# A one-core two-layer trunk with 32 routed experts per layer: routing from unnormed transposed rows, embedding products moved between later experts, half of the fourth down-weight loaded elsewhere

## The chip, the cores and the metric

The kernel runs on 1 core of one Trainium2 chip, in one launch, in float32. The metric is the device time of a run in microseconds (us); of several runs the median counts.

Engines are named as in the profile: PE is the matrix engine (PEld its weight loads), DVE the vector engine, ACT the scalar engine, POOL the GpSimd engine, SP the engine on whose queue nearly all transfers are issued, in program order. PSUM, the memory into which PE writes, has 8 banks of 128 x 512 floats; SBUF is the on-chip memory that holds weights and activations.

## The reference, cut to what matters

256 tokens of width 1024 pass two layers. A layer adds a mixer to the residual `h` (layer 0: a recurrent unit and sparse attention with one output projection; layer 1: retention), then a mixture of 32 experts, of which each token uses two of one group, then a gated embedding.

```python
for i in range(DEPTH):
    hn = rms_norm(h, mix_norm_g[i])
    ...                                       # mixer of layer i, with its output projection
    h = h + mix
    h = h + hier_moe(rms_norm(h, ffn_norm_g[i]), moe_w_group[i], moe_w_expert[i], moe_w_gate[i], moe_w_up[i], moe_w_down[i])
    e = rms_norm(p[i] @ ple_w_up[i], ple_norm_g[i])
    h = h + e * jax.nn.sigmoid(h @ ple_w_gate[i])

# in hier_moe: logits of 4 groups and 32 experts from the normed rows; the best group, its two best experts, their weights
for e in range(N_EXPERTS):
    hid = jax.nn.silu(xf @ w_gate[e]) * (xf @ w_up[e])
    out = out + combine[:, e:e + 1] * (hid @ w_down[e]).astype(jnp.float32)
```

## The kernel before, in words

The tokens are two tiles of 128. PE's work is a list of named jobs (`pe_jobs`); each job fills one PSUM bank by the table of `banks_of`, and a job waits until the job before it in its bank was emptied (`bank_free`) by the engine that reads it. Names end in tile and half: `out_10` is the output projection of layer 0 for tile 1, columns 0 to 511; `rout_10` the same of layer 1.

Weights pass through ten SBUF slots of 2 MB. An expert has three weights of 2 MB: gate, up and down. Before the experts of a layer begin, SP loads those of experts 0 to 2 into nine slots as these come free from the mixer's weights, the fourth gate into the tenth slot (`SPARE`), and half of the fourth up into `h` (`lent`), after ACT has copied `h` to the accumulators in PSUM (`seed`, semaphore `h_seeded`). From then on each load of SP waits until PE has read the weight that lay in its slot: the first such load is the other half of the fourth up (line 578), which waits for the gate and up products of expert 0 (line 896). The weights of expert e are loaded while experts e-3 to e-1 are computed. In the loop of SP an expert's loads go in the order up, down, next gate.

Between the mixer's output projection and expert 0 lies the routing. For each tile DVE adds the projection to `h` (line 1403, layer 1: line 1967); ACT sums the squares (line 1154); POOL takes the inverse root (line 1989); DVE norms the rows into `xn` (line 1386); PE transposes them in two halves (line 632); DVE and ACT copy the halves to `xT` with the gain (lines 1595 and 1271); PE multiplies with the router's weights (line 824). After both tiles DVE picks group and experts for both at once (lines 1604 to 1635, the last step gives `assign_ready`), PE counts (lines 855 to 858), DVE makes the ranks and the first picks, PE gathers the rows of expert 0 (line 866), DVE turns them and applies the gain (lines 1675 and 1677), and expert 0 begins (line 896).

The embedding product `p @ ple_w_up` (line 807) lies among these steps on PE, in four jobs `up{l}_{t}{half}`; ACT copies each and sums its squares (lines 1279 and 1280). Its 1 MB weight has a place of its own behind the ten slots, loaded before the experts; the gain `ple_norm_g` follows in two transfers of 256 KB (line 575), each of which reads 2 KB for every partition.

An expert on PE is: gate and up products (line 896), the gather for the next expert (866), the share turned (905), the down product (918), the combine into the accumulators (926).

## Time and profile before

| what | value |
|---|---|
| median of 3 runs | 1359.68 us (1355.57 to 1360.25) |
| profiled execution, span | 1357.9 us (the list of runs does not say which of them, if any, was profiled) |
| PE busy | 1071.7 us, 79% of the span |
| DVE, ACT, POOL busy | 389.8, 175.4 and 90.3 us |
| moved by DMA | 474.88 MB, mean 350 GB/s |
| chain that ended last | DMA 48%, PE 46%, DVE 2% |

The span is the time from the first to the last instruction; what a run's time holds beside it is not shown. The span lies 1.8 us below the median. Busy shares are means over very different stages: in the mixers DMA moves 110 to 330 GB/s, in the experts some 428.

### The profile page before, as it was taken

What the parts mean: (1) busy time and instruction counts of PE and PEld (TensorE: products, weight loads), DVE (VectorE), ACT (ScalarE), POOL (GpSimd) and SP (SyncE); (2) the same over time, 40 slices, a digit from 0 to 9 for tenths busy, and PEclk for the clock granted to TensorE, in tenths of its full rate; (3) what the DMA queues carried; (4) which work ended last, traced back from release to release, by engine and by line L of the source; (5) the groups of instructions that cost most, each with busy time, mean ns of one, the idle gap of its engine ahead of it and who ended that gap; (6) DMA issues with size and microseconds to landing.
All of it is one profiled execution on the core that took longest, in us unless ns stands there. A gap on an engine that the chain in (4) does not pass through costs nothing.

```text
span 1357.9 us, 26296 instructions
## 1 busy us (share of the span) xinstructions
PE 1071.7 (79%) x10978; PEld 636.9 (47%) x10978; DVE 389.8 (29%) x860; ACT 175.4 (13%) x422; POOL 90.3 (7%) x226
## 2 busy tenths in 40 slices
PE   6999988666677667679999999988667666766778
PEld 5885554333344334344588554545334333333333
DVE  1596323111112112112574544433111211211121
ACT  2225311000000000001121000221000000000000
POOL 0020011000000000000110100011000000000000
PEclk9999999888888888889999999999888888888889
DMA  9946599999999999999354235799999999999990
GB/s 361 327 194 259 223 401 425 429 429 429 428 429 428 430 428 430 428 410 330 139 179 145 110 124 239 284 393 427 427 428 429 428 429 428 430 428 429 429 413 38
DMA packets 57839, 474.88 MB, mean 350 GB/s; under 512 B 4056, under 2 KB 6104, under 8 KB 32192
## 3 DMA queue, kind: packets, MB, share of 16 engines
q1 hardware_dynamic: 56800, 470.32, 84.0%
q10 hardware_dynamic: 768, 2.57, 0.5%
q0 software_dynamic: 224, 1.31, 0.3%
q8 instruction: 35, 0.57, 0.2%
q14 instruction: 12, 0.10, 0.0%
HBM read 473.12 MB, written 3.16 MB: 351 GB/s over the span
## 4 chain that ended last, share of the span: by engine, by line
DMA 48%; PE 46%; DVE 2%; issue 2%; ACT 1%; SPq 1%; POOL 0%; DVEq 0%; ACTq 0%; POOLq 0%
DMA big<-in_moe_w_up_dram 48%; PE ps L896 10%; PE ps L679 8%; PE ps L651 7%; PE ps L1056 5%; PE ps L642 5%; PE ps L1118 2%; PE ps L632 2%; PE ps L918 1%; PE ps L807 1%; PE ps L926 1%; SPq L512 1%; PE ps L824 1%; DVE big L1687 0%; DMA h<-in_x_dram 0%
## 5 line engine op out<-in xcount | busy, mean ns | idle before, releaser
L896 PE MATMUL ps<-big 128*32 128x256 f32 x4064 | 324.1, 486 | 159.2 <-DMA big<-in_moe_w_up_dram 158.8
L896 PEld LDWEIGHTS ps<-big 128*32 128x32 f32 x4064 | 167.7, 138 | 310.4 <-issue 179.1
L1683 DVE SCALAR_TENSOR_TENSOR big<-big,ps 64x256 f32<-64x256 f32 x64 | 26.4, 413 | 683.7 <-ACT big L1303 683.7
L918 PE MATMUL ps<-big 128*32 128x256 f32 x2048 | 123.8, 382 | 58.1 <-DVE big L1692 58.1
L918 PEld LDWEIGHTS ps<-big 128*32 128x32 f32 x2048 | 59.8, 109 | 108.4 <-DVE big L1692 75.3
L926 PE MATMUL ps<-big 32*128 32x256 f32 x1024 | 73.3, 398 | 41.8 <-ACT big L1314 40.6
L651 PE MATMUL ps<-big,xT 128*128 128x512 f32 x224 | 98.1, 593 | 2.1 <-DVE xT L1392 1.3
L1303 ACT ACTIVATE big<-ps 64x256 f32<-64x256 f32 x64 | 24.1, 377 | 568.1 <-PE ps L896 568.1
L926 PEld LDWEIGHTS ps<-big 32*128 32x128 f32 x1024 | 49.5, 184 | 70.7 <-issue 70.7
L679 PE MATMUL ps<-big,xT 128*128 128x512 f32 x160 | 73.8, 620 | 1.5 <-ACT xT L1159 1.5
L642 PE MATMUL ps<-xT,big 128*128 128x256 f32 x320 | 69.9, 380 | 1.5 <-ACT xT L1165 1.5
L2016 POOL TENSOR_TENSOR big<-big,rk 128x64 f32<-128x64 f32 x64 | 18.8, 294 | 776.4 <-PE ps L905 747.0
L866 PE MATMUL ps<-xn,big 128*32 128x256 f32 x1056 | 69.3, 379 | 0.0
L651 PEld LDWEIGHTS ps<-big,xT 128*128 128x128 f32 x224 | 42.4, 190 | 51.8 <-issue 49.9
L642 PEld LDWEIGHTS ps<-xT,big 128*128 128x128 f32 x320 | 60.7, 190 | 11.5 <-issue 3.5
L679 PEld LDWEIGHTS ps<-big,xT 128*128 128x128 f32 x160 | 31.3, 199 | 40.3 <-issue 38.3
L866 PEld LDWEIGHTS ps<-xn,big 128*32 128x32 f32 x1056 | 34.9, 110 | 23.1 <-DVE rk L1645 1.5
L1314 ACT ACTIVATE big<-ps 128x256 f32<-128x256 f32 x64 | 24.5, 383 | 157.4 <-PE ps L918 157.4
L1056 PE MATMUL ps<-big 128*128 128x256 f32 x192 | 43.4, 379 | 0.0
L679 PE MATMUL ps<-big 128*128 128x512 f32 x96 | 41.8, 593 | 0.0
L905 PE MATMUL ps<-kept,big 128*32 128x128 f32 x1024 | 40.3, 273 | 0.0
L1056 PEld LDWEIGHTS ps<-big 128*128 128x128 f32 x192 | 36.5, 190 | 4.9
(236 smaller groups left out, 903.2 us busy)
## 6 DMA issues: line engine op xcount, KB each, us to landing
big<-in_moe_w_gate_dram SPq DMA_DIRECT2D x64, 2048.0 KB, 33.1
big<-in_moe_w_down_dram SPq DMA_DIRECT2D x62, 2048.0 KB, 38.9
big<-in_moe_w_up_dram SPq DMA_DIRECT2D x60, 2048.0 KB, 37.4
big<-in_od_w_in_dram SPq DMA_DIRECT2D x12, 2048.0 KB, 13.3
big<-in_ev_w_in_dram SPq DMA_DIRECT2D x6, 2048.0 KB, 21.4
big<-in_ple_w_gate_dram SPq DMA_DIRECT2D x8, 1024.0 KB, 19.0
big<-in_od_w_out_dram SPq DMA_DIRECT2D x4, 2048.0 KB, 7.9
big<-in_moe_w_up_dram SPq DMA_DIRECT2D x6, 1024.0 KB, 34.9
```

Of the source, the lines that this page charges most:

```text
L632: ins = nc.tensor.transpose(b[:, i * P:(i + 1) * P], src, ident)
L642: ins = nc.tensor.matmul(b[:, i * S:(i + 1) * S], w[:, k, m * P:(m + 1) * P], rhs[:, k, :], start=k == 0, stop=k == KD - 1)
L651: ins = nc.tensor.matmul(b, xT[:, k, t * P:(t + 1) * P], w[:, k, :], start=k == 0, stop=k == KD - 1)
L679: ins = nc.tensor.matmul(banks[job], lhs(k, t), w[:, kk, half * 512:(half + 1) * 512], start=k == 0, stop=k == kt - 1)
L866: ins = nc.tensor.matmul(ps[TOK * q:TOK * q + TOK, 4, 0:QD], pick[:, t, :], xn_t[:, t, q * QD:(q + 1) * QD], start=t == 0, stop=t == NT - 1)
L896: ins = nc.tensor.matmul(ps[TOK * i:TOK * i + TOK, 5, 0:2 * P].rearrange("p (b n) -> p b n", b=2), xe[:, k, :], (low if k < KD // 2 else w ...
L905: ins = nc.tensor.matmul(ps[TOK * q:TOK * q + TOK, 6, t * P:(t + 1) * P], share[:, t, :], ident, start=True, stop=True)
L918: ins = nc.tensor.matmul(ps[TOK * q:TOK * q + TOK, 7, 0:QD], hidT[:, k, :], wd[:, k, q * QD:(q + 1) * QD], start=k == 0, stop=k == KF - 1)
L926: ins = nc.tensor.matmul(ps[:, q, t * QD:(t + 1) * QD], shareT[TOK * q:TOK * q + TOK, t * P:(t + 1) * P], yb[TOK * q:TOK * q + TOK, :], st ...
L1056: ins = nc.tensor.matmul(b, lhs[:, k, :], rhs[:, k, :], start=k == 0 and len(i) == 1, stop=k == HALF - 1, skip_group_check=True)
L1118: ins = nc.tensor.matmul(b, lhs[:, k, :], rhs[:, k, :], start=k == 0 and fresh, stop=k == HALF - 1, skip_group_check=True)
L1683: ve.scalar_tensor_tensor(out=t2, in0=t2, scalar=1.0, in1=u2, op0=ALU.add, op1=ALU.mult).then_inc(gated_done, by)
```

## The change

The diff does five things.

1. **Routing.** PE transposes the rows of `h` itself, not yet normed, as soon as they are summed; the copies to `xT` are plain; POOL multiplies the router's weights with the gain once, early; the norm's factor is applied by DVE to the 36 logits of a token (line 1693). One tile (the first in `TILE_ORDER`: tile 0 in layer 0, tile 1 in layer 1) is transposed and routed, and its experts chosen, before the last quarter of the projection ends: PE does its steps between the two halves of that quarter. The choice by DVE is made tile by tile. DVE norms the rows of the second tile into `xn` after its choice, for the gather.
2. **Banks.** The four jobs of the projection always take banks 0 to 3 (`following` is raised to a multiple of 8 ahead of `out_00` and `rout_00`).
3. **Embedding products.** Their weight goes into `h` and their gain into the arena, both loaded within the stream of the experts, behind the gate of expert 7. PE makes the products of tile 0 ahead of expert 10 and of tile 1 ahead of expert 13, in the unused halves of banks 4 to 7, and waits for ACT to copy them. DVE scales them after both.
4. **Fourth down.** Its first half goes into `xT` once the second tile is routed (`lent_down`); only the other half follows in the slot of expert 0's down.
5. **Order of loads.** The fourth gate is issued ahead of the down of expert 2, and the slots of `rout2` and `rout3` have other releasing jobs, since `rout_10` is now the first of the last three products and `rout_01` the last.

```diff
+EMBEDDED = 10, 13
+TILE_ORDER = (0, 1), (1, 0)
...
         else:
+            if name in ("out_00", "rout_00"):
+                following += -following % BANKS
             b = following % BANKS
             following += 1
...
+        upw = h[:, :, :]
+        lent_down = xT2.rearrange("p (k n) -> p k n", k=KF // 2)
...
+                        if (e, kind) == (DEPTH - 1, DOWN):
+                            spare_gate(l)
                         if i == NSLOT - 1:
                             arena_free(l)
-                            plain(f"up{l}")
...
+                full(sync, f"route{l}_{TILE_ORDER[l][1]}")
+                sync.dma_start(lent_down, ed[l][:, DEPTH, 0:KF // 2, :]).then_inc(lent_down_landed, 16)
                 sync.wait_ge(h_seeded, QUARTERS * (l + 1))
+                sync.wait_ge(xn_ready, NT * (2 * l + 2))
                 sync.dma_start(lent, eu[l][:, LENT[1], 0:KD // 2, :]).then_inc(lent_landed, 16)
-                full(sync, f"up{l}_11")
-                for i in range(2):
-                    sync.dma_start(pleg[l][i], ple_norm_g[l:l + 1, i * BLK:(i + 1) * BLK].to_broadcast([P, BLK])).then_inc(
-                        pleg_loaded, 16)
                 expert_read(l, UP, 0)
...
                 expert_read(l, DOWN, 0)
-                expert(l, DOWN, DEPTH, 0)
+                sync.dma_start(held(EXPERT_SLOTS[l][0][DOWN], KF, D)[:, KF // 2:KF, :],
+                               ed[l][:, DEPTH, KF // 2:KF, :]).then_inc(weights_landed[0][DOWN], 16)
...
+                with sync.Fori(0, 1) as it:
+                    three_experts(it)
+                expert_read(l, UP, LENT[1])
+                sync.dma_start(upw, ple_w_up[l].rearrange("(k p) n -> p k n", p=P)).then_inc(up_landed, 16)
+                sync.dma_start(pleg, ple_norm_g[l:l + 1, :].to_broadcast([P, D])).then_inc(pleg_loaded, 16)
+                with sync.Fori(1, (LAST - EARLY) // DEPTH) as it:
+                    three_experts(it)
...
+            for t, half in ((0, 0), (0, 1), (1, 0)):
+                last_rows(t, half, range(4))
+            for c in range(2):
+                turn_rows(0, 0, c)
+            last_rows(1, 1, range(2))
+            for c in range(2):
+                taken(pe, f"ffnT0_0{c}")
+            route(0, 0, range(KD))
+            turn_rows(0, 1, 0)
+            last_rows(1, 1, range(2, 4))
...
+                second = TILE_ORDER[l][1]
+                taken(pe, f"ffnT{l}_{second}0")
+                route(l, second, range(4))
+                turn_rows(l, second, 1)
+                pe.wait_ge(half_turned, l + 1)
+                route(l, second, range(4, 6))
+                taken(pe, f"ffnT{l}_{second}1")
+                route(l, second, range(6, KD))
...
+                def embed(t):
+
+                    pe.wait_ge(up_landed, 16 * (l + 1))
+                    pe.wait_ge(pT_loaded, 16)
+                    for q in range(QUARTERS):
+                        for k in range(2):
+                            ins = nc.tensor.matmul(ps[:, 4 + q, QD:2 * QD], pT[:, l, k, t * P:(t + 1) * P],
+                                                   upw[:, k, q * QD:(q + 1) * QD], start=k == 0, stop=k == 1)
+                    ins.then_inc(embed_full, 1)
+                    pe.wait_ge(embed_taken, QUARTERS * (NT * l + t + 1))
...
+                def choose(t, done):
+
+                    full(dve, f"route{l}_{t}")
+                    emptied(f"route{l}_{t}", ve.tensor_scalar(lg[:, t, :], bank(f"route{l}_{t}")[:, 0:NG + NE],
+                                                              nrm[:, 2 + t:3 + t], float(D) ** 0.5, ALU.mult, ALU.mult))
...
+                turned(f, slice(0, 4), lambda ins: emptied(f"ffnT{l}_{f}0", ins))
+                inverse_root(f, 1)
+                dve.wait_ge(rstd_ready, NT * (2 * l + 1) + 1)
+                normal_rows(f)
+                choose(f, v)
+                add_row(f"{rows}_{s}1")
+                both_added(l, s)
+                turned(s, slice(4, 6), lambda ins: ins.then_inc(half_turned, 1))
+                turned(s, slice(6, 8), lambda ins: emptied(f"ffnT{l}_{s}1", ins))
+                inverse_root(s, 3, nrm[:, 4:5])
+                dve.wait_ge(rstd_ready, NT * (2 * l + 1) + 2)
+                choose(s, lambda ins: ins.then_inc(assign_ready, 1))
+                normal_rows(s)
```

**Place 1: PE, from the last attention logits of layer 0 into the first half of the output projection.** The logits are line 769 before and 811 after, the projection line 679 and 706. Before:

```order
L769 MATMUL ps<-big 128x256 [waits bank_free0]
L769 MATMUL ps<-big 128x256
L769 MATMUL ps<-big 128x256 [waits bank_free1]
L769 MATMUL ps<-big 128x256
L769 MATMUL ps<-big 128x256 [waits bank_free2]
L769 MATMUL ps<-big 128x256
L679 MATMUL ps<-big 128x512 [waits bank_free3,landed0,ya_ready]
```

After:

```order
L811 MATMUL ps<-big 128x256 [waits bank_free0]
L811 MATMUL ps<-big 128x256
L811 MATMUL ps<-big 128x256 [waits bank_free1]
L811 MATMUL ps<-big 128x256
L811 MATMUL ps<-big 128x256 [waits bank_free2]
L811 MATMUL ps<-big 128x256
L706 MATMUL ps<-big 128x512 [waits landed0,bank_free0,route_scaled,ya_ready]
```

The first job of the projection took bank 3, last used by the first logits of tile 0; now it takes bank 0, which held the second logits job of tile 1, and it waits for the router's weights with their gain.

**Place 2: PE, from the second half of the same projection to the last product of the router in layer 0.** Transposes are line 632 before and 659 after, the router 824 and 734, the embedding 807. Before:

```order
L679 MATMUL ps<-big,xT 128x512 x15
L632 MATMUL ps<-kept,xn 128x128 [waits xn_ready,landed10,bank_free4,pT_loaded,route_loaded]
...
L807 MATMUL ps<-big,pT 128x512 [waits bank_free1]
L807 MATMUL ps<-big,pT 128x512
L824 MATMUL ps<-wroute,xT 128x36 [waits bank_free6,bank_free7,bank_free4]
L824 MATMUL ps<-wroute,xT 128x36 x7
L632 MATMUL ps<-kept,xn 128x128 [waits bank_free0,xn_ready]
...
L824 MATMUL ps<-wroute,xT 128x36 [waits bank_free7,bank_free5,bank_free0]
```

After:

```order
L844 MATMUL ps<-big,xT 128x512 x11
L659 MATMUL ps<-kept,h 128x128 [waits bank_free4,bank_free0]
...
L844 MATMUL ps<-big,xT 128x512 x2
L734 MATMUL ps<-wroute,xT 128x36 [waits bank_free4,bank_free5]
L734 MATMUL ps<-wroute,xT 128x36 x7
L659 MATMUL ps<-kept,h 128x128 [waits bank_free6,bank_free2]
...
L844 MATMUL ps<-big,xT 128x512 x2
L734 MATMUL ps<-wroute,xT 128x36 [waits bank_free7,bank_free6]
L734 MATMUL ps<-wroute,xT 128x36 x3
L659 MATMUL ps<-kept,h 128x128 [waits bank_free5,bank_free3]
```

Three groups of transposes and the router of tile 0 now stand ahead of the projection's last two products; behind it stand eight router products and one group of transposes, and no embedding.

**Place 3: SP's queue, from the last loads ahead of the experts of layer 0 to the loop.** Before:

```order
L512 DMA big<-in_moe_w_down_dram 128x4096 [waits bank_full6]
L570 DMA big<-in_moe_w_gate_dram 128x4096 [waits bank_full2]
L572 DMA h<-in_moe_w_up_dram 128x2048 [waits h_seeded]
L575 DMA pT<-in_ple_norm_g_dram 128x512 [waits bank_full7]
L575 DMA big<-in_ple_norm_g_dram 128x512
L578 DMA big<-in_moe_w_up_dram 128x2048 [waits gu_full]
L512 DMA big<-in_moe_w_gate_dram 128x4096
L512 DMA big<-in_moe_w_down_dram 128x4096 [waits y_full]
```

After (the nine loads of one pass of the loop, up of expert 4 to gate of expert 7, are left out ahead of the embedding's):

```order
L549 DMA big<-in_moe_w_gate_dram 128x4096 [waits bank_full7]
L525 DMA big<-in_moe_w_down_dram 128x4096 [waits bank_full3]
L589 DMA xT<-in_moe_w_down_dram 128x2048 [waits bank_full7]
L592 DMA h<-in_moe_w_up_dram 128x2048 [waits xn_ready,h_seeded]
L594 DMA big<-in_moe_w_up_dram 128x2048 [waits gu_full]
L525 DMA big<-in_moe_w_gate_dram 128x4096
L598 DMA big<-in_moe_w_down_dram 128x2048 [waits y_full]
...
L614 DMA h<-in_ple_w_up_dram 128x2x1024 [waits gu_full]
L615 DMA big<-in_ple_norm_g_dram 128x1024
```

The embedding's weight and gain stand behind the experts' first loads instead of ahead of them, and two halves of the fourth down stand for one whole, the first of them ahead of the experts.

## Rows read from the trace of the kernel before

**Rows 1.** The page: the span, and GB/s in 40 equal slices of it.

```profile
span 1357.9 us, 26296 instructions
GB/s 361 327 194 259 223 401 425 429 429 429 428 429 428 430 428 430 428 410 330 139 179 145 110 124 239 284 393 427 427 428 429 428 429 428 430 428 429 429 413 38
```

**Rows 2.** The chain that ended last, layer 0 experts: start us, us, what.

```profile
212.87 27.93 DMA big<-in_moe_w_up_dram
```

**Rows 3.** Stretches: from:to, us, PE clock, DMA share, GB/s.

```profile
592.00:597.00 5.00, 1.00 1.01 409
602.00:610.00 8.00, 0.57 1.03 394
612.00:632.00 20.00, 1.00 1.05 387
180.00:590.00 410.00, 0.87 1.01 428
```

**Rows 4.** Transfers issued from 900 to 1300 us: count, KB, median us to landing.

```profile
big<-in_moe_w_up_dram SPq DMA_DIRECT2D x27, 2048.0 KB, 37.5
```

**Rows 5.** Timeline, layer 0, projection to the reloads: start us, us, engine, line, idle before.

```profile
139.51 14.00 PE L679 MATMUL ps<-big,xT 128*128 128x512 f32 x32
...
153.54 0.33 SPq L512 DMA_DIRECT2D big<-in_moe_w_down_dram  x1
...
165.51 0.20 DVE L1635 TENSOR_SCALAR assign<-rt 128x64 f32<-128x64 f32 x1
...
168.66 0.33 SPq L572 DMA_DIRECT2D h<-in_moe_w_up_dram  x1
...
173.66 0.33 SPq L578 DMA_DIRECT2D big<-in_moe_w_up_dram  x1
...
183.33 0.35 SPq L512 DMA_DIRECT2D big<-in_moe_w_up_dram  x1
```

**Rows 6.** Timeline, layer 1, the same places.

```profile
867.92 3.60 PE L1118 MATMUL ps<-big 128*128 128x512 f32 x8
...
883.54 0.20 DVE L1635 TENSOR_SCALAR assign<-rt 128x64 f32<-128x64 f32 x1
...
891.70 0.33 SPq L578 DMA_DIRECT2D big<-in_moe_w_up_dram  x1
```

**Rows 7.** Timeline, layer 0: single steps of the routing.

```profile
149.53 0.75 DVE L1386 TENSOR_SCALAR xn<-h,nrm 128x1024 f32<-128x1024 f32 x1 [0.66 <-POOL nrm L1989]
...
153.35 1.04 PE L632 MATMUL ps<-kept,xn 128*128 128x128 f32 x8
...
153.63 0.69 DVE L1403 TENSOR_TENSOR h<-h,ps 128x512 f32<-128x512 f32 x1 [2.75 <-PE ps L679]
...
156.68 1.95 PE L824 MATMUL ps<-wroute,xT 128*128 128x36 f32 x16 [0.58 <-issue]
...
162.79 0.20 DVE L1604 COPY lg<-ps 128x36 f32<-128x36 f32 x1 [2.87 <-PE ps L824]
...
163.29 0.36 DVE L1615 SCALAR_TENSOR_TENSOR r<-lg,r,kept 128x4 f32<-128x4 f32 x2
```

**Rows 8.** Timeline, layer 0: the last logits on PE, DVE's reading of those of tile 1.

```profile
113.60 4.07 PE L769 MATMUL ps<-big 64*128 64x128 f32 x32
...
117.34 2.48 DVE L1557 SCALAR_TENSOR_TENSOR big<-ps,big 128x512 f32<-128x512 f32 x4
```

**Rows 9.** Stretches that begin with an issue on an idle queue, columns of group 3.

```profile
153.54:164.00 10.46, 1.00 0.92 367
168.66:180.00 11.34, 1.00 0.87 312
871.54:898.00 26.46, 1.00 0.94 361
```

**Rows 10.** Timeline, layer 0: embedding products on PE, ACT's square.

```profile
162.59 2.82 PE L807 MATMUL ps<-big,pT 128*128 128x512 f32 x6
...
163.29 0.59 ACT L1280 ACTIVATE ps<-ps 128x512 f32<-128x512 f32 x1
```

More of the change, by code:

```diff
@@ L695, in gain_rows, with turn_rows, route @@
                 end(f"gain{l}", ins)
+            def turn_rows(l, t, c):
+                taken(pe, f"{('out', 'rout')[l]}_{t}{c}")
+                transposes(f"ffnT{l}_{t}{c}", [h[:, t, k * P:(k + 1) * P] for k in range(4 * c, 4 * c + 4)])
+            def route(l, t, ks):
+                name = f"route{l}_{t}"
+                b = bank(name) if ks[0] else begin(name)
+                for k in ks:
+                    ins = nc.tensor.matmul(b[:, 0:NG + NE], xT[:, k, t * P:(t + 1) * P], wroute[:, l, k, :],
+                                           start=k == 0, stop=k == KD - 1)
+                if ks[-1] == KD - 1:
+                    end(name, ins)
             xn_t = xn[:, :].rearrange("p (t d) -> p t d", t=NT)
@@ L795, in _, with last_rows @@
             gain_rows(0)
-            outs(lambda k, t: ybT[:, k - 4, t * P:(t + 1) * P], "out1", 4, 8)
+            out1 = slot(arrived("out1"), 4, D)
+            def last_rows(t, half, ks):
+                for kk in ks:
+                    ins = nc.tensor.matmul(bank(f"out_{t}{half}"), ybT[:, kk, t * P:(t + 1) * P],
+                                           out1[:, kk, half * 512:(half + 1) * 512], start=False, stop=kk == 3)
+                    if kk == 3:
+                        end(f"out_{t}{half}", ins)
+            for t, half in ((0, 0), (0, 1), (1, 0)):
[8 more added lines that the diff above has]
+            last_rows(1, 1, range(2, 4))
             for s in (gu_full, share_full, y_full):
@@ L1283, in seed, with square_sum, turned @@
-                def seed(q):
+                f, s = TILE_ORDER[l]
+                rows = ("out", "rout")[l]
+                def square_sum(t, cols, into):
+                    sc.activation(xn[:, t * D + cols.start:t * D + cols.stop], h[:, t, cols], ACT.Square,
+                                  accum_out=nrm[:, into:into + 1]).then_inc(ffn_sumsq_ready, 1)
+                def turned(t, c):
+                    copy_out(f"ffnT{l}_{t}{c}", xT[:, 4 * c:4 * c + 4, t * P:(t + 1) * P],
+                             bank(f"ffnT{l}_{t}{c}").rearrange("p (m s) -> p m s", m=4))
@@ L1285, in seed @@
+                for c in range(2):
+                    taken(act, f"{rows}_{f}{c}")
+                square_sum(f, slice(0, D), f)
+                turned(f, 1)
+                taken(act, f"{rows}_{s}0")
+                square_sum(s, slice(0, BLK), s)
+                turned(s, 0)
+                taken(act, f"{rows}_{s}1")
+                square_sum(s, slice(BLK, D), 4)
+                for q in range(QUARTERS):
+                    full(act, f"acc{l}_{q}")
                     sc.activation(ps[:, q, :].rearrange("p (t n) -> p t n", t=NT), h[:, :, q * QD:(q + 1) * QD],
@@ L1393, in scaled_half, with add_row, both_added @@
                                                bc(g[:, 0:4], 2, [P, 4, P]), ALU.mult))
-            def add_rows(name, norm=None):
-                for t in range(NT):
-                    for half in range(2):
-                        job = f"{name}_{t}{half}"
-                        hh = h[:, t, half * 512:(half + 1) * 512]
-                        full(dve, job)
-                        emptied(job, ve.tensor_tensor(hh, hh, bank(job), ALU.add))
-                        taken(dve, job)
-                    dve.sem_inc(h_ready, 1)
-                    if t == 0 and norm is not None:
-                        normalise(norm, 0)
+            def add_row(job):
+                t, half = int(job[-2]), int(job[-1])
+                hh = h[:, t, half * 512:(half + 1) * 512]
+                full(dve, job)
+                emptied(job, ve.tensor_tensor(hh, hh, bank(job), ALU.add))
+            def both_added(l, t):
+                for half in range(2):
+                    taken(dve, f"{('out', 'rout')[l]}_{t}{half}")
+                dve.sem_inc(h_ready, 1)
             for s in (xe_ready, gated_done, hid_done, hidT_ready):
@@ L1963, in _ @@
             dve.wait_ge(out_parts_used, 1)
-            emptied("rout_11", ve.tensor_tensor(h22, h22, bank("rout_11"), ALU.add))
-            for job, part in (("rout_00", h11), ("rout_01", h12), ("rout_10", h21)):
-                full(dve, job)
-                emptied(job, ve.tensor_tensor(part, part, bank(job), ALU.add))
-                taken(dve, job)
-                if job == "rout_01":
-                    dve.sem_inc(h_ready, 1)
-                    normalise(3, 0)
-            taken(dve, "rout_11")
-            dve.sem_inc(h_ready, 1)
+            add_row("rout_11")
+            add_row("rout_10")
+            both_added(1, 1)
+            add_row("rout_00")
             moe(1)
```

299 lines of the change are left out of this document (143 added, 156 removed).

## Prediction

> **What bounds the kernel now.** I read the page first. Its slices [rows 1] show two plateaus at about 428 GB/s, the experts of layers 0 and 1, and valleys of 110 to 330 GB/s, the mixers. The chain that ended last goes through PE in the mixers and, in the experts, through pieces like that of 27.93 us in which PE waits for an up weight [rows 2]. In the experts the queue has no gaps (DMA share 1.01 from 180 to 590 us) while PE runs at a mean clock of 0.87 [rows 3]. An up weight lands 37.5 us after its issue [rows 4], though 2 MB (2.10 MB decimal) need 4.9 us at 428 GB/s: the rest is queueing.
>
> So the expert stage lasts bytes over rate, counted from the moment the queue starts to run without a gap. That is the first reload, issued at 173.66 us in layer 0 and 891.70 in layer 1 [rows 5, 6], when expert 0 has read its gate and up. Whatever brings it forward shortens the layer by as much; every byte moved behind it lengthens the layer by its transfer time. What PE, ACT or DVE do behind it is free as long as the queue stays full. The change acts on both sides of that line.
>
> **The routing (parts 1 and 2).** Layer 0: the projection ends at 139.51 + 14.00 = 153.51, the choice of experts (`assign_ready`) at 165.51 + 0.20 = 165.71, so 12.20 us pass; in layer 1 867.92 + 3.60 = 871.52 to 883.74, 12.22 us [rows 5, 6]. From the choice to the first reload it is 7.95 us in both, through steps that the change leaves alone or takes off PE; I keep them.
>
> Ahead of the projection's end PE now does three groups of four transposes and one router product. Eight transposes take 1.07 us to the next instruction (busy 1.04), a router product 1.95 [rows 7]: 3 x 0.53 + 1.95 = 3.54 us, which the end moves back. They wait for nothing: DVE's sum of a quarter takes 0.69 us [rows 7], and the two products set between them last 1.74 us (four of the 32 passes that fill 14.00). Behind the end come: half the router product of the second tile, 0.97; its last four transposes, 0.53 (DVE's sum, 0.12 + 0.69, runs under the 0.97); a copy of half a bank on DVE, 0.14 + some 0.38 (half of the 0.69, with a fixed part); its quarter of the router product, 0.5, under which the second copy runs; the last quarter, 0.5. That is 3.1 us. The inverse root starts when the second copy is issued off DVE, at 2.4, and takes 0.15 + 0.66 [rows 7], so 3.24 with signalling: both ends meet. Then the choice for one tile. For two it took 162.79 to 165.71, 2.92 us, and five of its ten steps are issued twice; the pair of one is 0.36 [rows 7]. Without the second of each I get 2.92 - 5 x 0.17 = 2.07 (bounds: 1.46, a half, and 2.92). In sum 3.24 + 2.07 = 5.3. The choice for the first tile fits between the end of its router product and the last sum (2.07 us in 0.53 + 1.74), with 0.2 us to spare.
>
> 12.20 - 3.54 - 5.3 = **3.36 us earlier**, in each layer.
>
> In layer 0 the banks take some back. The projection's first job used a bank read long before; now it uses the bank of `logit1_1`, the second of four that DVE reads from 117.34 for 2.48 us, so free at 117.34 + 2 x 0.62 = 118.58, while PE is through with the logits at 117.67 [rows 8]. **0.95 us later** (bounds 0.9, and 0 if something behind were late anyway; PE has no slack to the projection's end, so the first). The gain on the router's weights, one POOL instruction, is due only here, some 100 us after the loads of the start. In layer 1 the reading of the banks runs several us ahead. So 2.4 us in layer 0, 3.4 in layer 1.
>
> **The queue's start.** From an idle queue, the first 10.46 us after an issue moved 3.84 MB, 8.97 us' worth at 428 GB/s: the stream runs as if from 1.49 us after its issue [rows 9]. Before, gain and lent half are still under way at the first reload. From 168.66 to 180 us 3.54 MB came; less the lent half (1.05) and the gain (0.52), 1.96 MB of reloads: as if from 175.41, 1.75 us after issue. Layer 1, from 871.54: 9.55 MB less 6.29 for three whole weights and 1.57: as if from 894.06, 2.36 us after [rows 9]. With the gain out of the way I take 1.49: 0.26 and 0.87 us back.
>
> **Bytes behind the line (parts 3 and 4).**
> - Embedding weight, 1.05 MB in rows of 4 KB. The gate weights, rows of the same length, run at 387 GB/s: 2.71 us; at full rate 2.45 [rows 3].
> - Its gain, 0.52 MB: at least 1.22 us at full rate. Before, it was slower. In layer 0 the lent half should be through at 168.66 + 1.49 + 2.45 = 172.6, and the reloads run as if from 175.41: at most 2.8 us; by the same sum 3.9 in layer 1. Now it reads 4 KB rows instead of 2 KB; I take 2.4 between the ends.
> - Half of the fourth down is saved, 2.45 us; the half that stays runs as the halves of expert 31 do, 409 GB/s [rows 3], 0.11 us slower. The lent half of the down itself goes into some 10 us of idle queue time ahead of the reload.
>
> Together 2.71 + 2.4 - 2.34 = **2.8 us later** per layer (bounds 1.2 and 4.3).
>
> **The embedding's work.** A tile is 16 passes of 256 columns on PE, 3.8 us by half of 2.82 / 6 each, then eight ACT instructions of up to 0.59 us that PE waits for, 4 to 5 us [rows 10]; DVE's scaling behind expert 13's turn adds 3 to 4. PE stands about 9 us at expert 10 and up to 13 at expert 13. Cover: an up waits 37.5 - 4.9 = 32 us in the queue [rows 4]; PE may be that late before the queue runs dry. I cost it at nothing.
>
> **Sum.** Layer 0: -2.4 - 0.26 + 2.8 = +0.1. Layer 1: -3.4 - 0.87 + 2.8 = -1.5. In all -1.4 us on a span of 1357.9. Which run was profiled isn't shown; on the median of 1359.68 this gives **1358.3 us**. So the start is won, and most of it is paid back in bytes.
>
> **Rivals.**
> - *The queue runs dry behind the line.* After the first reload only 4 MB (4.19 decimal, formerly 5) are due until the next up, which came 9.67 us later [rows 5]; they last 9.8. A late expert 1 tears a hole, up to 1.5 us a layer: 1361.3. For it: 0.1 us of margin. Against: the next issue meets the same 1.49 us of delay, so they offset.
> - *The routing isn't earlier.* If the first tile's choice outlasts its 2.27 us, or the root comes late, the last sum queues behind it on DVE, then transposes, router and gather. With no gain from it: +0.95, -1.1, +5.6, so 1365.1.
> - *Embedding stalls reach the queue* (the other side). If PE stood over 32 us at expert 10 or 13, each us beyond would lengthen the stage; a stall of 35 to 40 us at both in both layers costs 12 to 32 us: 1370 to 1390. Against: I find 9 to 13.
> - *Pieces pay a fixed cost.* The halves of expert 31, queued behind each other, ran at 409 GB/s [rows 3], so a piece costs a tenth of a us. If each instead paid the 1.49 us of an idle queue's start, three pieces for one whole weight add 3 us a layer: 1364.3. The Trainium skill, "DMA: Bandwidth & Descriptors", section "Bandwidth", says to batch to at least 1 MiB, with 6.15 us for 1 MB alone; by that, weight, gain and half would cost some 9 us a layer instead of 2.8, an estimate from that page, and the run 1370. The 409 GB/s speak against applying it to a full queue.
> - *The bytes are cheap and the clock kind.* At the low end of the bytes (1.2) 3.2 us come back. From 602 to 610 us PE has a mean clock of 0.57 [rows 3], between 1.2 and 2.4 GHz, under the gate products on the chain: 8 x 0.43 = 3.4 us lost, and a shifted end may meet more or less of it. Both good: 1351.7.
>
> **How the numbers follow.** Forecast 0.63; hole 0.06; no earlier routing 0.11; stalls 0.05; fixed cost 0.04; cheap and kind 0.11. Range: routing 0.8 us either way a layer, bytes 1.5, clock 3.4, not all together: 1352 to 1364.5, which leaves out the stalls, most of the fixed cost and the kind end. Within 0.5% (6.8 us, about what a measurement tells from no change) lie forecast, hole, lost routing and part of the fixed cost: 0.80. Faster, below 1352.9: 0.11, the kind case. Slower, above 1366.5: 0.09.
>
> **What would show it.** The first reload 2.4 and 3.4 us earlier relative to the start of its layer's mixer; `assign_ready` 5.3 us behind the projection's end; PE waiting about 1 us at its first projection product in layer 0; 2.8 us more between the first reload and the last up's landing, less the quicker start; no dip in GB/s at experts 10 to 14. I'm wrong if the choice of the first tile delays the last sum, if the queue dips ten us behind the reload, or if the gain costs well over 3 us.

## The result, and the profile after

The changed kernel takes **1370.29 us** (median of 4 runs, 1368.86 to 1374.95); the kernel before took 1358.54 beside it (1355.57 to 1360.25). The ratio is 1.0096, 95% interval 1.008 to 1.0113: slower by about 1%, clear of the noise. 1358.3 us were predicted, 1364.5 was the end of the range, and "slower" had a chance of 0.09. The forecast was wrong.

The page of the changed kernel: the span, the clock granted to PE in 40 slices (tenths), the GB/s [rows 1].

```profile
span 1368.3 us, 26372 instructions
PEclk9999899898988888889999999989898888888899
GB/s 359 322 197 220 284 343 425 429 428 428 426 429 428 428 427 429 429 409 330 129 124 185 123 124 175 319 357 427 427 428 427 425 428 429 429 428 428 429 418 60
```

The two plateaus stand as before. The valley between them has become longer. To find the places I compare single instructions of both timelines. First the changed kernel, in order of time: the last logits of layer 0, the first projection product, the routing [rows 5], embedding products and expert 13's gate, the last up of layer 0, the start of layer 1's mixer, the routing of layer 1 [rows 6], the last up of layer 1. Columns: start us, us, engine, line, operands, count, idle before and what ended it.

```profile
114.02 4.07 PE L811 MATMUL ps<-big 64*128 64x128 f32 x32
...
119.20 3.24 PE L706 MATMUL ps<-big 128*128 128x512 f32 x7 [1.11 <-DVE big L1622]
...
156.29 1.88 PE L844 MATMUL ps<-big,xT 128*128 128x512 f32 x4
...
163.40 0.18 DVE L1714 TENSOR_SCALAR assign<-rt 128x32 f32<-128x32 f32 x1
163.63 0.37 PE L899 MATMUL ps<-assign,kept 128*1 128x32 f32 x4 [1.46 <-DVE assign L1714]
...
166.25 1.93 PE L910 MATMUL ps<-xn,big 128*32 128x256 f32 x16 [0.82 <-issue]
169.36 5.62 PE L940 MATMUL ps<-big 128*32 128x256 f32 x64 [1.18 <-DVE big L1771]
...
175.04 0.33 SPq L594 DMA_DIRECT2D big<-in_moe_w_up_dram  x1
...
328.00 3.72 PE L871 MATMUL ps<-h,pT 128*128 128x256 f32 x16
335.06 6.38 PE L940 MATMUL ps<-big 128*32 128x256 f32 x64 [3.34 <-ACT ps L1375]
...
597.33 1.93 PE L940 MATMUL ps<-big 128*32 128x256 f32 x32 [0.46 <-DMA big<-in_moe_w_up_dram]
...
640.70 13.90 PE L678 MATMUL ps<-big,xT 128*128 128x512 f32 x32
...
656.74 13.97 PE L678 MATMUL ps<-big,xT 128*128 128x512 f32 x32 [1.28 <-DVE xT L1459]
675.45 1.09 PE L659 MATMUL ps<-kept,big 128*128 128x128 f32 x4 [4.73 <-DVE xn L1915]
...
677.91 3.62 PE L1104 MATMUL ps<-big,xT 128*128 128x256 f32 x8
...
692.00 1.04 PE L659 MATMUL ps<-kept,big 128*128 128x128 f32 x8
...
884.21 1.88 PE L1166 MATMUL ps<-big 128*128 128x512 f32 x4
...
891.31 0.18 DVE L1714 TENSOR_SCALAR assign<-rt 128x32 f32<-128x32 f32 x1
...
902.53 0.33 SPq L594 DMA_DIRECT2D big<-in_moe_w_up_dram  x1
...
1324.02 1.93 PE L940 MATMUL ps<-big 128*32 128x256 f32 x32 [0.46 <-DMA big<-in_moe_w_up_dram]
```

The same places of the kernel before that are not in its rows ahead of the prediction:

```profile
167.69 1.07 PE L866 MATMUL ps<-xn,big 128*32 128x256 f32 x16
...
169.94 3.66 PE L896 MATMUL ps<-big 128*32 128x256 f32 x64
...
593.29 1.93 PE L896 MATMUL ps<-big 128*32 128x256 f32 x32 [0.46 <-DMA big<-in_moe_w_up_dram]
...
637.59 13.97 PE L651 MATMUL ps<-big,xT 128*128 128x512 f32 x32 [0.84 <-ACT big L1335]
...
653.71 13.97 PE L651 MATMUL ps<-big,xT 128*128 128x512 f32 x32 [1.28 <-DVE xT L1392]
667.52 1.04 PE L632 MATMUL ps<-kept,big 128*128 128x128 f32 x8
668.39 1.89 PE L1056 MATMUL ps<-big,xT 128*128 128x256 f32 x8
...
680.48 1.04 PE L632 MATMUL ps<-kept,big 128*128 128x128 f32 x8
...
1311.73 1.93 PE L896 MATMUL ps<-big 128*32 128x256 f32 x32 [0.45 <-DMA big<-in_moe_w_up_dram]
```

How far the changed kernel is behind at each place (start after less start before), and what each stretch added:

| place | behind, us | added since the row above |
|---|---|---|
| last logits of layer 0 (114.02 against 113.60 [rows 8]) | 0.42 | |
| first reload, layer 0 [rows 5] | 1.38 | routing +0.96 (predicted -2.4) |
| last up, layer 0 | 4.04 | queue +2.66 (predicted +2.5) |
| mixer of layer 1 | 3.03 | end of layer 0 -1.01 |
| its transposes at 692.00 and 680.48 | 11.52 | **+8.49** (predicted nothing) |
| first reload, layer 1 [rows 6] | 10.83 | rest of mixer and routing -0.69 (predicted -3.4) |
| last up, layer 1 | 12.29 | queue +1.46 (predicted +1.9) |
| end of the span | 10.4 | end of layer 1 -1.89 |

The first row is not the change's doing: among the profiled runs of the changed kernel and its variants, whose code is the same up to there, these logits start anywhere between 113.27 and 116.08 us. So what counts is the distance between two places. The queue did about what was forecast, and two things didn't: a stall in layer 1's mixer where the diff changes no line, and a routing that chooses earlier but doesn't reload earlier. The choice is ready at 163.40 + 0.18 = 163.58 (before 165.71) and at 891.49, which is 3.8 us earlier against the mixer (7.75 us behind where the mixer was 11.52 behind). From there to the first reload it takes 11.46 and 11.04 us, where it took 7.95 and 7.96. The windows of these stretches in the changed kernel (from:to, us, busy time of each engine, clock, DMA share, GB/s):

```profile
core 0: us, PE busy (x) PEld busy (x) DVE busy (x) ACT busy (x) POOL busy (x), PEclk, DMA share, GB/s
158.00:163.00 5.00, 3.65 (x25) 2.54 (x23) 3.15 (x13) 2.16 (x5) 0.55 (x1) 1.00 0.79 275
163.00:174.00 11.00, 8.37 (x78) 4.46 (x82) 3.74 (x19) 0.98 (x3) 0.96 (x3) 0.53 0.61 258
890.00:901.00 11.00, 7.54 (x71) 4.06 (x74) 4.49 (x23) 1.90 (x5) 0.97 (x3) 0.53 0.83 353
674.00:682.00 8.00, 6.06 (x18) 4.92 (x19) 2.65 (x7) 1.58 (x3) 2.53 (x2) 0.57 0.49 187
186.04:190.04 4.00, 2.69 (x45) 1.71 (x48) 1.37 (x4) 0.63 (x2) 0.95 (x3) 1.00 0.97 358
175.04:205.04 30.00, 25.14 (x464) 14.75 (x456) 7.66 (x21) 3.87 (x11) 2.86 (x9) 1.00 0.96 389
```

In both routings the granted clock is 0.53 of full speed, mostly the lower of the two levels (1.2 GHz). The kernel before had 1.00 there ([rows 9], and this window of layer 0), with PE busy almost throughout:

```profile
163.00:174.00 11.00, 10.85 (x113) 5.17 (x115) 4.88 (x30) 7.19 (x18) 0.97 (x3) 1.00 0.55 202
```

In layer 0 the gather of expert 0 takes 1.93 us in place of 1.07, and its gate and up products 5.62 in place of 3.66.

### The profile page after: what moved, and what is told of

Same layout as the page of the kernel before. It is cut to its first block, busy times and chain, and to the rows that moved or that the text cites. A ratio compares the mean times of both kernels' runs of the same rounds, so it can differ in the third digit from the quotient of the medians.

```text
span 1368.3 us, 26372 instructions
## 1 busy us (share of the span) xinstructions
PE 1073.8 (78%) x11016; PEld 649.1 (47%) x11016; DVE 391.1 (29%) x870; ACT 175.5 (13%) x438; POOL 91.6 (7%) x227
## 4 chain that ended last, share of the span: by engine, by line
PE 47%; DMA 44%; DVE 4%; issue 2%; ACT 2%; SPq 1%; DVEq 0%; ACTq 0%; POOL 0%; POOLq 0%
DMA big<-in_moe_w_up_dram 44%; PE ps L940 11%; PE ps L706 7%; PE ps L678 7%; PE ps L1104 5%; PE ps L669 5%; PE ps L963 2%; PE ps L1166 2%; PE ps L659 2%; PE ps L972 1%; PE ps L844 1%; DVE big L1781 1%; SPq L525 1%; PE ps L871 1%; PE ps L734 1%
## 5 line engine op out<-in xcount | busy, mean ns | idle before, releaser
L940 PE MATMUL ps<-big 128*32 128x256 f32 x4064 | 320.4, 482 | 156.4 <-DMA big<-in_moe_w_up_dram 141.4
L963 PE MATMUL ps<-big 128*32 128x256 f32 x2016 | 122.1, 382 | 57.4 <-DVE big L1786 57.4
L678 PE MATMUL ps<-big,xT 128*128 128x512 f32 x224 | 98.0, 593 | 1.3 <-DVE xT L1459 1.3
L678 PEld LDWEIGHTS ps<-big,xT 128*128 128x128 f32 x224 | 42.5, 190 | 50.6 <-issue 48.7
L706 PE MATMUL ps<-big,xT 128*128 128x512 f32 x128 | 58.2, 613 | 1.5 <-ACT xT L1215 1.5
L706 PEld LDWEIGHTS ps<-big,xT 128*128 128x128 f32 x128 | 24.8, 198 | 31.6 <-issue 29.6
```

The lines of the kernel that those rows point to most:

```text
L678: ins = nc.tensor.matmul(b, xT[:, k, t * P:(t + 1) * P], w[:, k, :], start=k == 0, stop=k == KD - 1)
L706: ins = nc.tensor.matmul(banks[job], lhs(k, t), w[:, kk, half * 512:(half + 1) * 512], start=k == 0, stop=k == kt - 1)
L940: ins = nc.tensor.matmul(ps[TOK * i:TOK * i + TOK, 5, 0:2 * P].rearrange("p (b n) -> p b n", b=2), xe[:, k, :], (low if k < KD // 2 else w ...
L963: ins = nc.tensor.matmul(ps[TOK * q:TOK * q + TOK, 7, 0:QD], hidT[:, k, :], (low if k < KF // 2 else wd)[:, k, q * QD:(q + 1) * QD], start ...
```

## The experiments

Theories: (A) **clock**: PE's clock falls in the routing because the embedding products, with which PE filled its waits there, are gone; every PE step from the choice to the reload becomes slower. (B) **banks**: keeping the projection's jobs on banks 0 to 3 moves other jobs of the same counter too, and the first transposes of layer 1's mixer now wait for a bank that is read late. Rivals: the queue pays more than forecast (bytes or holes), or the routing's new order is late by itself.

**e1, the four old banks.** The jobs `rq0_0` to `rq1_1` (the first projection of layer 1's mixer) had banks 7, 0, 1, 2 and got 4 to 7; their transposes have fixed banks, 5 and 7.

```diff
-            b = following % BANKS
+            b = {"rq0_0": 7, "rq1_0": 0, "rq0_1": 1, "rq1_1": 2}.get(name, following % BANKS)
```

> The changed kernel, with the four jobs of the rotated queries and keys (rq0_0, rq1_0, rq0_1, rq1_1) put back into the banks that they had before the change: 7, 0, 1, 2 instead of 4, 5, 6, 7. Theory (banks and clock): in the changed kernel the transposes of the first rotated tile wait 4.73 us for the bank of rq1_0, which DVE reads only behind its work on the weight tiles; PE's clock falls in this wait, and the next 56 products take 14.05 instead of 12.09 us. Without it 8.5 us come back: 1361.8 us, and the transposes follow the products within 0.2 us. Rival (PE waits there for weights or for the rotation itself): the wait stays, 1370 us.

Measured: 1363.05 us, ratio to before 1.0046 (1.0029 to 1.0063), 7.2 us less than the changed kernel. Its timeline has no wait ahead of the transposes:

```profile
657.64 13.97 PE L678 MATMUL ps<-big,xT 128*128 128x512 f32 x32 [1.28 <-DVE xT L1459]
671.45 1.04 PE L659 MATMUL ps<-kept,big 128*128 128x128 f32 x8
```

**b1, from the other side**: the kernel before with nothing but the alignment of the counter. It moves every job that the counter numbers behind `out_00`, the projections' own among them.

```diff
+            if name in ("out_00", "rout_00"):
+                following += -following % BANKS
```

> The kernel before with one line of the change alone: the projections' jobs begin at bank 0 (out_00 and rout_00 raise the running bank to a multiple of 8). Theory (banks): out_00 waits 1.1 us for DVE's reading of logit1_1, and the first rotated transposes wait 4.7 us for the bank of rq1_0 with a clock loss behind, in sum 9.6 us: 1368 us. Rival (the banks matter only together with the new order of the routing): 1358.5 us.

Measured: 1364.77 us, ratio 1.005 (1.0032 to 1.0067), 7.6 us above the kernel before measured beside it (1357.16). The wait is there:

```profile
668.21 1.09 PE L634 MATMUL ps<-kept,big 128*128 128x128 f32 x4 [4.72 <-DVE xn L1824]
```

Theory B is shown: two lines of bank numbering cost some 7 us. e1 is the clean test, since it moves only the four jobs; b1's 7.6 us also hold some 1.1 us of waiting at the first projection product of layer 0, and stay below the 9.6 expected. In the changed kernel the transposes of tile 0, bank 5, wait for `rq1_0`, which DVE rotates (line 1915, 674.88) only after 8.7 us of work on tiles (lines 1873 to 1901, from 665.39); PE waits 4.73 us, and behind that its clock is 0.57 in the window 674 to 682, so that the next eight passes take 3.62 us in place of 1.89.

The moved banks also took a wait away: the kernel before waits 0.84 us for ACT (line 1335) ahead of the mixer's first products (637.59), and e1 does again (641.52), the changed kernel (640.70) doesn't. `rq0_0` there no longer takes bank 7, which ACT empties. That is most of the 1.01 us gained at the end of layer 0, and 8.49 less 0.84 is what e1 should give back: 7.65, for 7.2 measured.

**b2, the kernel before with its embedding products left out** (the semaphore alone is raised).

```diff
-                    ins = nc.tensor.matmul(bank(name) if k else begin(name), pT[:, l, k, t * P:(t + 1) * P],
-                                           w[:, k, half * 512:(half + 1) * 512], start=k == 0, stop=k == 1)
-                    if k:
-                        end(name, ins)
+                    if not k:
+                        begin(name)
+                    else:
+                        pe.sem_inc(bank_full[BANK[name]], 1)
```

> The kernel before with the embedding products left out (their banks are passed on unwritten, so that ACT copies what lies in them; the embedding part of the result is missing). All waits stay. Theory (clock): these products kept PE's clock up in the routing; without them it falls to half there, and counting, gather and the first gate and up products take some 3.6 us longer in each layer: 1365.5 us. Rival (they are only a burden on the way to expert 0): the first reload comes as early as before or up to 2 us earlier in each layer, 1354.5 to 1358.5 us.

Measured: 1368.20 us, ratio 1.008 (1.0061 to 1.0099). With *less* work the kernel is slower by 11 us (1357.16 for the kernel before, measured beside it). Its window and its timeline:

```profile
163.00:180.00 17.00, 12.03 (x111) 7.06 (x115) 5.06 (x31) 7.08 (x18) 0.96 (x3) 0.60 0.53 203
```

```profile
168.02 0.20 DVE L1635 TENSOR_SCALAR assign<-rt 128x64 f32<-128x64 f32 x1
...
180.21 0.33 SPq L578 DMA_DIRECT2D big<-in_moe_w_up_dram  x1
```

From the choice to the reload: 180.21 - 168.22 = 11.99 us, against 7.95 with the embedding products between. In layer 1, counted from the start of the mixer's products, the first reload is 6.55 us later than before. The profiled run, the fastest of the four, is only 5.9 us longer than the profiled one of the kernel before, since the queue and the ends of the layers gave some back. The mean clock of the whole span says the same of every run: 0.903 to 0.909 in the four of b2, 0.915 to 0.921 in the 17 of the kernel before. This supports A without any of the change's other parts: the products were cover for the clock.

**e2, fillers from the last router product on**: `busy(b, n)` is n products of 256 columns into bank b, which nobody reads; 4 before the choice, 2 before the first pick, 2 behind the gather, in the changed kernel.

```diff
+                busy(4, 4)
                 pe.wait_ge(assign_ready, l + 1)
...
-                settled(4)
+                busy(4, 2)
                 pe.wait_ge(first_pick, l + 1)
...
                 gather(None, UNITS)
+                busy(5, 2)
```

> The changed kernel with eight more products on PE in the gaps of the routing, on constants and into banks that nobody else uses there: four ahead of the wait for assign_ready, two ahead of the first gather, two behind it. Their results are overwritten. Theory (clock): in the changed kernel PE stands still for most of 161 to 164 us, its granted clock falls to half until 173.8, and the counting, the first gather and the gate and up products of expert 0 take 0.7, 0.9 and 2.0 us longer. With the fillers the clock stays at 1.00 there, the first reload comes 3.6 us earlier behind the projection's end in each layer: 1363 us. Rival (the chain through DVE is late by itself, the clock only follows): the first reload stays where it is or comes later by the fillers, 1370 us or more.

Measured: 1367.93 us, ratio 1.0067 (1.0051 to 1.0084). Only 2.4 us of the 7 came back. The clock fell all the same (0.56 from 162 to 169 us), and the fillers themselves ran slowly:

```profile
161.83 2.88 PE L880 MATMUL ps<-kept 128*128 128x256 f32 x8
...
171.15 3.66 PE L947 MATMUL ps<-big 128*32 128x256 f32 x64
```

Expert 0 is back at full speed (3.66). In layer 1 the clock fell only under the first fillers (3.66 us, where the same four take 1.99 in e12) and was back from 893.42 us on, but those fillers ended 2.1 us after the choice (891.30). The fillers began too late, and stood in the way, so that e2 doesn't decide A.

**e5, fillers from the first tile's router product on**, on top of e1: a pair ahead of the second tile's transposes, after its first router products, ahead of and behind the half bank's wait, and 6, 2 and 4 single ones at the places of e2.

> The changed kernel with the four turned-query jobs of layer 1 back in their old banks, and with products into banks that nobody reads, set between and behind the router products from the first tile's router product on, so that PE has wide products to do through the whole routing. Clock theory: the granted clock stays at 1.00 until the first reload, the steps from the choice to the first reload take about 8 us in place of 11.1 to 11.5; three of the fillers (0.43 us each) stand on the path, so the first reload comes 2.2 us earlier per layer than with the old banks alone, at 172.4 and about 892.8 us, and the time is 1358.5 us (with the old banks alone 1363.0). Rival, the lost time is in waits that the clock doesn't set: the first reload isn't earlier than 174.7 us and the time is 1363 to 1366 us.

Measured: 1368.03 us, ratio 1.0072 (1.0048 to 1.0095). The clock is held, PE is busy without a break:

```profile
158.00:164.00 6.00, 6.00 (x35) 4.71 (x34) 3.00 (x13) 1.32 (x3) 0.30 (x1) 1.00 0.42 128
164.00:178.00 14.00, 14.00 (x142) 9.44 (x145) 5.15 (x26) 2.80 (x6) 1.21 (x4) 1.00 0.65 246
```

But a pair of fillers takes 0.95 us, where I had counted 0.43 for each filler on the path and only three of them, so that they cost what the clock gives: the choice comes at 167.62, 7.1 us behind the projection's end in place of 5.4, and the reload at 177.51, 62.06 us behind the start of the last logits in place of e1's 60.91. My expectation of the clock was right, that of the time wrong by the price of the fillers.

**e9 and e10, fewer fillers**: two of the products that clear the accumulators moved into the 0.52 us wait for the half bank, fillers only in waits (e9), and one pair more on the path (e10).

> The changed kernel with the old banks of the four turned-query jobs; two of the four products that clear the accumulators stand in the 0.5 us in which PE waits for the copied half bank, and products into banks that nobody reads fill the waits for the choice (6), for the first pick (2) and for the gathered rows (4), none of them ahead of a product on the path. If that is work enough to keep the clock at 1.00: 8 us from the choice to the first reload, which comes at 171.3 us in layer 0, and 1356 us for the kernel. If the clock falls all the same, as it did with fillers from 161.8 us on: first reload at 174.5 to 175 us, and 1363 us.

> The kernel of e9 with two more such products between the first tile's router product and the transposes of the second tile, which stand on the path: 0.5 us later per layer. If they are what keeps the clock at 1.00: first reload at 171.8 us in layer 0, and 1357 us. If the clock falls all the same: 175 us and 1364.

Measured: e9 1361.13 us, ratio 1.0022 (1.0009 to 1.0034); e10 1363.04, ratio 1.0038 (1.0019 to 1.0057). In layer 0 both kept 1.00. In layer 1 both lost it for a while, at the same code:

```profile
158.00:174.00 16.00, 16.00 (x140) 10.57 (x142) 8.05 (x39) 3.72 (x8) 1.52 (x4) 1.00 0.67 263
874.00:890.00 16.00, 16.00 (x121) 10.83 (x123) 7.46 (x36) 3.23 (x7) 1.53 (x4) 0.89 0.87 368
```

(e9; the fillers ahead of the choice took 4.43 us there, 2.86 in layer 0.) In layer 1 PE was recorded busy through all 16 us, and the clock fell all the same. The pair of e10 didn't protect it either, in the one run profiled, the slowest of its ten (1367.08; the fastest took 1357.59).

**e12, trimmed**: e9 with 4, 1 and 2 fillers, and the output projection's jobs of layer 0 on banks 3, 0, 1, 2.

> The kernel of e9 with fewer of the products into banks that nobody reads (4 before the choice, 1 before the first pick, 2 behind the gather, so that they end before what they wait for), and with the four projection jobs of layer 0 in a turn of banks that are free earlier. In e9 the fillers ended 0.9 us after the choice and 0.8 us after the gathered rows: without that, 8.0 to 8.3 us from the choice to the first reload in both layers in place of 9.5 in layer 0, and 1.1 us less wait at the first projection product: 1361.1 - 2 x 1.4 - 1.1 = 1357.2 us, no different from the kernel before. If the trimmed fillers no longer keep the clock at 1.00, 11 us from the choice to the reload and 1362 us.

Measured: **1355.61 us** (1353.34 to 1358.69, 12 runs), ratio 0.9987 (0.9975 to 0.9998): faster than the changed kernel, and level with the one before: the interval only just leaves out 1. Windows of both routings, and the timeline:

```profile
158.00:174.00 16.00, 15.18 (x163) 9.46 (x161) 8.59 (x40) 3.92 (x9) 1.63 (x5) 1.00 0.73 271
874.00:890.00 16.00, 14.70 (x165) 9.24 (x167) 8.71 (x38) 4.00 (x9) 2.12 (x6) 1.00 0.93 378
```

```profile
164.28 0.18 DVE L1727 TENSOR_SCALAR assign<-rt 128x32 f32<-128x32 f32 x1
...
168.60 3.66 PE L952 MATMUL ps<-big 128*32 128x256 f32 x64
...
172.32 0.33 SPq L594 DMA_DIRECT2D big<-in_moe_w_up_dram  x1
```

172.32 - 164.46 = 7.86 us from the choice to the reload, and 7.87 in layer 1. Beside the fillers and the moved clearing products nothing in these stretches differs from e1, where they are 11.36 and 11.18 us: A is shown, at 3.4 us a layer: with cover the clock is 1.00 and the steps take their old time.

**e6, e7, e8, e11, the queue's terms**, each from e1: without the gain's transfer, without the embedding weight's, with the fourth down whole, and all three.

```diff
-                sync.dma_start(pleg, ple_norm_g[l:l + 1, :].to_broadcast([P, D])).then_inc(pleg_loaded, 16)
...
-                sync.dma_start(upw, ple_w_up[l].rearrange("(k p) n -> p k n", p=P)).then_inc(up_landed, 16)
...
-                sync.dma_start(lent_down, ed[l][:, DEPTH, 0:KF // 2, :]).then_inc(lent_down_landed, 16)
...
-                sync.dma_start(held(EXPERT_SLOTS[l][0][DOWN], KF, D)[:, KF // 2:KF, :],
-                               ed[l][:, DEPTH, KF // 2:KF, :]).then_inc(weights_landed[0][DOWN], 16)
+                expert(l, DOWN, DEPTH, 0)
```

> The changed kernel with the old banks of the four turned-query jobs, without the transfer of the embedding's gain (the scaled embedding takes what lies there, so the output lacks the gain). Price of the prediction: 2.4 us per layer behind the first reload, so the stretch from the first reload to the last up's landing falls from 422.6 to 420.2 in layer 0 and the time to 1358.2 us. At the low bound of 1.2: 421.4 and 1360.6. If the gain is what the prediction missed in the bytes, over 3.5 us per layer: under 419 and under 1356.

> The changed kernel with the old banks of the four turned-query jobs, without the transfer of the embedding weight (the embedding products take what lies in its place, so the output lacks the weight). Price of the prediction: 2.7 us per layer, so the stretch from the first reload to the last up's landing falls from 422.6 to 419.9 in layer 0 and the time to 1357.6 us. If the weight costs what a piece on an idle queue would, 4 us per layer: 418.6 and 1355.

> The changed kernel with the old banks of the four turned-query jobs, the fourth down loaded whole behind the first reload as before, nothing lent. Price of the prediction: half a weight saved 2.34 us per layer, so the stretch from the first reload to the last up's landing rises from 422.6 to 424.9 in layer 0 and the time to 1367.7 us. Rival, the lent half ahead of the reload holds up what comes behind it: the first reload's weights land earlier without it, the stretch rises by less than 1 us and the time stays at 1363 to 1365 us.

> The changed kernel with the old banks of the four turned-query jobs, without the transfers of the embedding's gain and of its weight (the output lacks both) and with the fourth down loaded whole: behind the first reload it moves the bytes of the kernel before that has no embedding products. If the three prices add up (gain -1.1, weight -2.4, whole down +1.3, the means over the layers of three runs that changed one each), the stretch from the first reload to the last up's landing is 419.9 us and the time 1358.6. If the stretch is 417.7, as in that kernel, all of what the queue lost is in these three transfers, and the time is 1354 us. If it stays near 420, about 2 us per layer lie in something else than the bytes.

Measured, the stretch from the first reload's issue to the last up's second half, layers 0 and 1, and the time:

| kernel | layer 0 | layer 1 | time, us | ratio to before |
|---|---|---|---|---|
| e1 | 422.56 | 421.65 | 1363.05 | 1.0046 (1.0029 to 1.0063) |
| e6, no gain | 420.80 | 421.14 | 1360.29 | 1.0024 (1.0012 to 1.0036) |
| e7, no weight | 420.34 | 419.00 | 1360.01 | 1.0015 (1.0002 to 1.0028) |
| e8, down whole | 423.29 | 423.53 | 1367.20 | 1.007 (1.0049 to 1.0091) |
| e11, all three | 419.15 | not apart | 1359.23 | 1.0005 (0.9987 to 1.0023) |

As means over the layers the gain costs 1.1 us, the weight 2.4, and lending half the down saves 1.3. The sizes are rough. The stretches of e1, e2, e5, e9, e10 and e12, alike there, lie between 421.65 and 422.57; but the kernel before and b1, whose transfers behind the reload are the same, have 419.63 and 418.32 in layer 0, so that two single traces can differ by 1.3 us without a cause in the edit. e11's 419.15 and 1359.23 us are what the three prices add up to (419.9 and 1358.6 expected). The times agree in sign and rough size: above the kernel before measured beside each, e1 has 5.9 us, e6 2.1, e7 1.8, e8 9.0. In e8 the rate eleven us behind the reload is 418 GB/s, where the changed kernel has 358:

```profile
187.74:191.74 4.00, 2.69 (x45) 1.71 (x48) 1.37 (x4) 0.64 (x2) 0.96 (x3) 1.00 0.98 418
176.74:206.74 30.00, 25.14 (x464) 14.73 (x456) 7.65 (x21) 3.87 (x11) 2.87 (x9) 1.00 0.98 404
```

Over the first 30 us that is 404 against 389 GB/s, 0.45 MB or 1.05 us: the hole that was a rival of the prediction. In layer 1 the same two kernels moved 404 and 397 GB/s, about half of that. The hole can account for most of what lending half a weight falls short of its price, 1.3 us saved for 2.34.

## Why the prediction was wrong

**The step that failed first:** "From the choice to the first reload it is 7.95 us in both, through steps that the change leaves alone or takes off PE; I keep them." They took 11.46 and 11.04. The instructions are the same; their speed isn't. The prediction knew that the clock falls to half, but looked for it only under the gate products [rows 3]. In the routing it read 1.00 [rows 9] as a property of the place. It went with the work of the embedding products in PE's waits, six passes behind the router alone [rows 10], and the change took this work away. What was forecast of the routing up to the choice was right: 163.58 - (156.29 + 1.88) = 5.41 us behind the projection's end (5.3 forecast), 5.40 in layer 1, and 1.11 us of waiting at the first projection product (0.95). Taking clock and order apart, the earlier routing is worth what was forecast: in e12 the first reload stands 172.32 - 116.08 = 56.24 us behind the start of the last logits, against 60.06 before, 3.8 us earlier with that wait gone too.

**The step that failed second:** only the projection's own banks were followed ("In layer 1 the reading of the banks runs several us ahead"). The counter `following` is raised for all jobs behind them. The four jobs of the next mixer's first projection moved to other banks, two of them onto the banks of the transposes that follow at once: 8.5 us in the trace, 7.2 in the run that moved only these four back. With 3.5 and 3.1 us more from the choice to the reload this covers the miss: -1.4 forecast, +6.6 and +8.5, less 2.9 at the ends of the layers, make 10.8, for 10.4 in the trace.

**Sizes.** The bytes behind the reload: gain 1.1 for 2.4 (near the bound at full rate, 1.22), weight 2.4 for 2.71, half down -1.3 for -2.34, in part by the hole. Together 2.2 for 2.8. The quicker start was priced at 0.26 and 0.87; b2, whose queue is empty at the reload, has a stretch of 417.66 us against 419.63 before, so up to 2.0. How much of that is the start stays open: b1, whose start is no quicker, has 418.32, and e11, which moves b2's bytes behind the reload, 419.15. The net, +2.66 and +1.46 us measured for +2.5 and +1.9, came out close, in part by luck.

**The embedding's work** cost nothing, as forecast: from the start of the products to the next gate PE passed 7.06 us at expert 13 (328.00 to 335.06) and 6.74 at expert 10, where 13 and 9 were forecast, and the GB/s of both slices stayed at 428.

**The rivals.** The hole is real, 1 us in layer 0 and about half of that in layer 1. "The routing isn't earlier" gave the right place, the first reload, by a wrong mechanism. The end of layer 1 gained 1.9 us, as the rival of the kind clock had it: the first 16 passes of the gate products take 7.10 us there for 8.80. That is luck: at the end of layer 0 the same passes take 9.28 us before, 9.36 in the changed kernel and 7.11 in b1, whose code is the kernel before's there.

**What stays open** is when exactly the clock holds. Its fall needs no long wait: the longest of PE from 150 us to the choice in the changed kernel is 1.46 us. The Trainium skill, "TensorE: Matmul & The Clock Gate", section "A second HAM failure mode: psum-queue depth-cycling", says that a PE which idles briefly and often between groups of products can swing between its two clocks. The trace of the changed kernel agrees, with 3.65 us busy of the 5 us ahead of the fall; that of e9 doesn't, where the clock of layer 1 fell with PE busy 16.00 of 16 us. Nor does filling the waits settle it: e2 filled the waits from 161.83 us on and lost the clock, and e9 kept it in layer 0 and lost it in layer 1 with the same instructions. That e12 keeps it in both is seen in one profile. Of its other runs only the mean clock of the span is on record, 0.919 to 0.924 against e1's 0.915 to 0.920; where in a run it fell isn't.

## What to carry to other kernels

Before work is taken out of a stretch of short dependent steps, ask what it did for PE's clock: if PE waited there and the clock was 1.00, price the steps that remain at half speed too, and as a rival. A number that is drawn from a running counter (banks, slots, turns) belongs to every job behind the place where the counter is changed: list all jobs whose number moves, and look at each for its next writer and its late reader. Where a transfer is split so that less stands behind the start of a stream, check that what is left lasts until the next issue.

## What the runs showed that was not expected

Leaving out the embedding products made the kernel before 11 us slower (1368.20 against 1357.16). Products into a bank that nobody reads, with two clearing products moved into a wait and another turn of banks (some 1.1 us of it expected from the banks), made the changed kernel's mended form 7.4 us faster (e12 against e1), with no byte and no result changed.
